# First modulation by quarters beside three open products, and the attention as interleaved streams

**Trace summary.** The page is one execution under the profiler, slowest core; times in us unless marked ns, Lnnn a source line. Parts: engine busy times, 40 slices in busy tenths (PEclk is TensorE's granted clock), DMA queues, the critical chain, the costliest instruction groups (busy, mean ns, idle before and its releaser), DMA issues.

```text
span 3270.2 us, 32921 instructions
## 1 busy us (share of the span) xinstructions
PE 2859.5 (87%) x12732; PEld 2298.8 (70%) x12732; DVE 2260.0 (69%) x3091; ACT 1352.1 (41%) x1676; POOL 136.4 (4%) x200
## 2 busy tenths in 40 slices
PE   0588979858899899999877998877998999999999
PEld 0466868736677777777656886665877788888887
DVE  6777578656699797777776667777555665556656
ACT  1333243323544444444445444444434444434443
POOL 0100010010000000000001001110000000000000
PEclk9999989978999999999998999988999999999999
DMA  9796466567567676777746886554654555555554
GB/s 360 289 343 243 169 226 214 169 210 288 202 241 250 233 257 238 258 262 267 262 166 219 313 292 215 199 175 163 226 218 154 193 181 184 189 181 189 184 181 154
DMA packets 140252, 732.22 MB, mean 224 GB/s; under 512 B 17408, under 2 KB 19264, under 8 KB 78784
## 3 DMA queue, kind: packets, MB, share of 16 engines
q1 hardware_dynamic: 73248, 505.05, 42.6%
q10 hardware_dynamic: 56416, 189.23, 17.1%
q0 software_dynamic: 10432, 35.83, 3.3%
HBM read 708.57 MB, written 21.47 MB: 223 GB/s over the span
## 4 chain that ended last, share of the span: by engine, by line
PE 65%; DVE 17%; DMA 9%; ACT 5%; issue 3%; POOL 1%; ACTq 0%; SPq 0%; DVEq 0%; POOLq 0%
PE psum L1714 19%; PE psum L1715 19%; PE psum L1716 19%; DVE w_lo L2293 4%; DVE mod_raw L2317 3%; PE psum L1706 3%; DMA raw<-w_ada 2%; DMA mod_raw<-w_ada 2%; ACT w_hi L2035 2%; PE psum L1805 1%; DVE ff_y L2293 1%; DVE raw L2317 1%; DVE mod_rest L2317 1%; DVE da_qk L2293 1%; DMA c_rows<-c 1%
## 5 line engine op out<-in xcount | busy, mean ns | idle before, releaser
L2293 DVE TENSOR_TENSOR w_lo<-raw,w_hi 128x1024 fp32r<-128x1024 f32 (+1 forms) x880 | 1070.3, 1223 | 622.8 <-ACT w_hi L2035 617.8
L2035 ACT ACTIVATE w_hi<-raw 128x1024 fp32r<-128x1024 f32 (+1 forms) x880 | 921.6, 1055 | 922.3 <-PE psum L1716 874.8
L1714 PE MATMUL psum<-w_hi,act_a_hi 128*128 128x512 f32 (+1 forms) x2016 | 834.4, 414 | 72.9 <-DVE w_lo L2293 50.4
L1715 PE MATMUL psum<-w_lo,act_a_hi 128*128 128x512 f32 (+1 forms) x2016 | 811.0, 402 | 0.0
L1716 PE MATMUL psum<-w_hi,act_a_lo 128*128 128x512 f32 (+1 forms) x2016 | 809.7, 402 | 0.0
L1714 PEld LDWEIGHTS psum<-w_hi,act_a_hi 128*128 128x128 f32 x2016 | 390.9, 194 | 169.5 <-DVE w_lo L2293 59.4
L1716 PEld LDWEIGHTS psum<-w_hi,act_a_lo 128*128 128x128 f32 x2016 | 390.1, 194 | 91.9
L1715 PEld LDWEIGHTS psum<-w_lo,act_a_hi 128*128 128x128 f32 x2016 | 391.6, 194 | 83.2
L1714 PE MATMUL psum<-w_hi,act_b_hi 128*128 128x512 f32 x640 | 264.1, 413 | 0.0
L1716 PE MATMUL psum<-w_hi,act_b_lo 128*128 128x512 f32 x640 | 256.9, 401 | 0.0
L1715 PE MATMUL psum<-w_lo,act_b_hi 128*128 128x512 f32 x640 | 256.9, 401 | 0.0
(11 more groups left out here) (435 smaller groups left out, 2788.9 us busy)
## 6 DMA issues: line engine op xcount, KB each, us to landing
raw<-w_ff SPq DMA_DIRECT2D x128, 1024.0 KB, 4.8
mod_raw<-w_mod ACTq DMA_DIRECT2D x192, 512.0 KB, 5.4
raw<-w_ffn_up SPq DMA_DIRECT2D x88, 1024.0 KB, 6.5
raw<-w_in SPq DMA_DIRECT2D x80, 1024.0 KB, 6.1
mod_raw<-w_ada ACTq DMA_DIRECT2D x128, 512.0 KB, 5.3
raw<-w_ffn_down SPq DMA_DIRECT2D x44, 1024.0 KB, 6.7
raw<-w_ada SPq DMA_DIRECT2D x32, 1024.0 KB, 5.8
raw<-w_in_moba SPq DMA_DIRECT2D x24, 1024.0 KB, 7.0
```

Source lines behind the costliest of these rows:

```text
L1714: e.matmul(out, act.hi[:, k0 + k, rows], hi[:, k, :], start=first and k == 0, stop=False)
L1715: e.matmul(out, act.hi[:, k0 + k, rows], lo[:, k, :], start=False, stop=False)
L2035: e.activation(hi, src, ACT.Copy).then_inc(s.w_hi, 1)
L2293: return e.tensor_tensor(out, a, b, op)
```

**Old kernel.**

| what | before |
|---|---|
| median of 3 runs | 3269.37 us (3262.74 to 3273.07) |
| the profiled execution, its own time | 3271.96 us |
| its span in the profile | 3270.2 us |
| busy, share of the span: TensorE (PE) | 2859.5 us, 87% |
| weight loads (PEld, beside PE) | 2298.8 us, 70% |
| VectorE (DVE) | 2260.0 us, 69% |
| ScalarE (ACT) | 1352.1 us, 41% |
| GpSimd (POOL) | 136.4 us, 4% |
| chain of work that ended last | PE 65%, DVE 17%, DMA 9%, ACT 5%, issue 3% |
| moved by DMA | 732.22 MB, mean 224 GB/s |
| mean granted clock of TensorE | 0.954 |

**Task.**

```python
# first block
mod = (silu(c) @ w_ada + b_ada)                  # six vectors of 2048
sh1, sc1, g1, sh2, sc2, g2 = split(mod, 6)
h = rms_norm(x, norm_mix) * (1.0 + sc1) + sh1
x = x + g1 * hybrid_mixer(h, w_in, w_out, ...)   # proj = h @ w_in: retention, RWKV and MoBA columns
...
# second block: differential attention, 8 heads, 256 rows against 512 keys
s = einsum('bhqd,bhkd->bhqk', q, k) * scale
p = softmax(s).reshape(B, 8, 2, Q_BLOCK, Lk)
a = p[:, :, 0] - lam * p[:, :, 1]
o = einsum('bhqk,bhkd->bqhd', a, v)
heads = rmsnorm(o, subln_w) * (1.0 - lam_init)
```

**Patch.**

`first_modulation` becomes the stream `first_quarters`: the tiles of `w_ada` come in an order of four quarters (four shift tiles, four scale tiles), through four slots of their own (`x_res`, the staging buffer and two of the later modulations' slots); after each quarter its features are normalized and split. `opened` holds three products open in six PSUM banks, and does a quarter of each as soon as a quarter of the features is there. Two spare banks are left until the third product is emptied. The later modulations wait until the last quarter is normalized, and the stream of the RWKV codes starts after the three products. The mask tables are loaded without a wait. In the attention the two row tiles are two streams of period 2 with semaphores and a buffer of probabilities each; the buffer `a_t` is shared, and the outputs of the heads are a third stream.

```diff
-    spare = Banks([psum[:, b, :] for b in range(4, 8)], never)
+    spare = Banks([psum[:, b, :] for b in range(6, 8)], never)
...
     def emptied(turn):
+        if turn == 2:
+            read = tick(s.pair_free[2])
+            spare.add([psum[:, 4, :], psum[:, 5, :]], read)
+            return read
         pairs.release(turn, tick(s.pair_free[turn]))
         return pairs.free[turn]
...
     def modulations():
+        while "mix_normed" not in tok:
+            yield
         for _ in range(MOD_SLOTS - 1):
             load_mod_rows()
...
-    W.add(ins["w_in_codes"], [0], k_full, RW_CODES)
-    W.add(ins["w_in_rkv"], range(3), k_full)
+    for k in k_full:
+        W.add(ins["w_in_codes"], [0], [k], RW_CODES)
+        W.add(ins["w_in_rkv"], range(2), [k])
+    W.add(ins["w_in_rkv"], [2], k_full)
...
+    def first_quarters():
+
+        slots = [x_res[:, 0, :], x_res[:, 1, :], park.staging[:, :, :, :].rearrange("p b t n -> p (b t n)"),
+                 m.mod_raw[:, 0:2, :].rearrange("p b n -> p (b n)")]
+        quarter = KT // 4
+        tiles = [(part, qd * quarter + n) for qd in range(4) for part in range(2) for n in range(quarter)]
+        source, landed, free = iter(tiles), deque(), [never for _ in slots]
...
+        for i, (part, k) in enumerate(tiles):
+            qd, n = k // quarter, i % len(slots)
+            if i % (2 * quarter) == 0:
+                turns = []
+                for pair in (2 * qd, 2 * qd + 1):
+                    step("norm_rows", out=places[pair], src=places[pair], rms=m.rms[:, 0, :], free=never, ready=[r])
+                    scaled = tick(s.norm_rows)
+                    bank, bank_free, turn = spare.take()
+                    turned = tick(s.norm_tr)
+                    step("norm_turn", rows=scaled, src=places[pair], bank=bank, free=bank_free, base_in=base_in)
+                    turns.append((pair, bank, turn, turned))
+            b = part * KT + k
+            free[n] = tick(s.ada_row)
+            step("ada_row", slot=slots[n], row=c_rows[:, :, :].rearrange("p h n -> p (h n)"),
+                 bias=mod_b["ada"][:, b:b + 1], dst=mod_cols[:, part, k:k + 1], landed=landed.popleft(),
+                 silu_in=silu_of["rows"], cols_in=cols_in)
+            load(n)
+            if i == quarter:
+                W.ahead()
+            if (i + 1) % (2 * quarter):
+                yield
+                if i % (2 * quarter) in (2, 5):
+                    yield
+                continue
+            ks = slice(qd * quarter, (qd + 1) * quarter)
+            step("mod_scale", dst=mod_cols[:, 1, ks], norm=col["norm_mix"][:, ks], last=free[n], plus=1.0)
+            tok["mix"] = tick(s.mod_col)
+            for pair, bank, turn, turned in turns:
+                ks = slice(PART_KT * pair, PART_KT * (pair + 1))
+                made, rounded, done = tick(s.norm_feat), tick(s.norm_hi), tick(s.norm_lo_v)
+                step("norm_features", bank=bank, turned=turned, mod=tok["mix"], free=never, feat=places[pair],
+                     scale=mod_cols[:, 1, ks], shift=mod_cols[:, 0, ks], made=made, hi=act_a.hi[:, ks, :],
+                     lo=act_a.lo[:, ks, :], act_free=never, rounded=rounded, on_pool=False)
+                spare.release(turn, made)
+                act_a.ready[pair] = done
+            tok[f"quarter{qd}"] = done
+            yield
...
+    quarters = stream(first_quarters(), 1)
+    need("quarter0")
     mods = stream(modulations(), 2)
-    normed_activation(rows, 0, "mix", act_a, None, [r])
...
-    rw_parked = [park.product(act_a, [proj_codes[1:, :]], 0, RW_CODES)]
...
-    stream(rwkv_codes(rw_parked[0]), 2, 1)
-    rw_parked += [park.product(act_a, [a[1:, :] for a in proj_rw], j * QC) for j in range(3)]
+    def opened(act, plans):
+
+
+        held = [pairs.take(), pairs.take(), (psum[:, 4:6, :], never, 2)]
+        n_parts = KT // PART_KT
+        for quarter in range(4):
+            need(f"quarter{quarter}")
+            for (banks, free, turn), (width, dst, c0) in zip(held, plans):
+                for part in range(quarter * n_parts // 4, (quarter + 1) * n_parts // 4):
+                    hi, lo, landed, at = W.take()
+                    for t in range(TT):
+                        step("products", t=t, out=banks[:, t, 0:width], act=act, k0=part * PART_KT, hi=hi, lo=lo,
+                             landed=landed, ready=act.ready[part], free=free, first=part == 0, last=part == n_parts - 1)
...
+                        advance()
+                if quarter == 3:
+                    epilogue, stored = park.to(dst, c0, width)
+                    epilogue(banks, done, turn)
+                    rw_parked.append(stored[0])
+                    if len(rw_parked) == 1:
+                        stream(rwkv_codes(rw_parked[0]), 2, 1)
+
+    rw_rows = [a[1:, :] for a in proj_rw]
+    opened(act_a, [(RW_CODES, [proj_codes[1:, :]], 0), (NW, rw_rows, 0), (NW, rw_rows, QC)])
+    rw_parked.append(park.product(act_a, rw_rows, 2 * QC))
...
+        def attend(t):
+
+            dv, da, dt = s.da_v[t], s.da_a[t], s.da_t[t]
             for h in range(DA_HEADS):
...
+                yield
+                for m_ in range(2):
...
+                    step("da_scores", t=t, m_=m_, q_t=q_t, k_t=k_t, bank=bank, free=free, prepared=prepared,
+                         prod=prod, v=v)
+                    spare.release(turn, e)
+                yield
+                v, d = base(dv, 4)
+                step("da_mix", t=t, e=e, v=v, lam_in=lam_in)
+                yield
+                while a_t_free[0] is None:
                     yield
...
+                step("da_probs_turn", t=t, bank=bank, free=free, d=d, turned=turned, a_t_free=a_t_free[0])
+                a_t_free[0] = None
+                spare.release(turn, c_a)
+                yield
...
+                step("da_values", t=t, bank=bank, free=free, c_a=c_a, vv=vv, prod=prod,
+                     on_free=tok[f"out{h - 1}"] if h >= 1 else never)
...
     stream(prepare, 3)
-    stream(attend, 1)
+    for t in range(TT):
+        stream(attend[t], 2, t)
+    stream(outputs, 2)
```

More of the change, by code:

```diff
@@ L132, in __init__ @@
         self.part_used = sem("part_used")
-        self.pair_free = [sem("pair_free0"), sem("pair_free1")]
+        self.pair_free = [sem(f"pair_free{n}") for n in range(3)]
         self.ada_row, self.mod_used = sem("ada_row_added"), sem("mod_row_added")
+        self.ada_in = [sem(f"ada_in{n}") for n in range(4)]
         self.mod_col = sem("mod_columns")
@@ L165, in __init__ @@
         self.prep_v, self.prep_a, self.prep_t = sem("prep_v"), sem("prep_a"), sem("prep_t")
-        self.da_v, self.da_a, self.da_t = sem("da_v"), sem("da_a"), sem("da_t")
+        self.da_v = [sem(f"da_v{t}") for t in range(TT)]
+        self.da_a = [sem(f"da_a{t}") for t in range(TT)]
+        self.da_t = [sem(f"da_t{t}") for t in range(TT)]
+        self.do_v, self.do_a, self.do_t = sem("da_out_v"), sem("da_out_a"), sem("da_out_t")
         self.pool_t, self.pool_a, self.pool_v = sem("pool_t"), sem("pool_a"), sem("pool_v")
@@ L225, in release, with add @@
         self.free[n] = point
+    def add(self, banks, point):
+        self.banks += banks
+        self.free += [point for _ in banks]
 class Act:
@@ L312, in taken, with ahead @@
         self.used += 1
+        self.ahead()
+    def ahead(self):
         while self.made < self.used + SPLIT_SLOTS - 1 and (self.blocks or self.loaded or self.block):
@@ L637, in __init__, with to @@
             self.n = 0
-        def product(self, act, dst, c0, width=NW, func=ACT.Copy):
+        def to(self, dst, c0, width=NW, func=ACT.Copy):
             b = self.n % 2
@@ L653, in epilogue, with product @@
                 stored.append(self.free[b][0])
+            return epilogue, stored
+        def product(self, act, dst, c0, width=NW, func=ACT.Copy):
+            epilogue, stored = self.to(dst, c0, width, func)
             product(act, KT, width, epilogue)
@@ L670, in plan_block, with load @@
     r = inverse_rms(0, summed)
+    def first_quarters():
[4 more added lines that the diff above has]
+        source, landed, free = iter(tiles), deque(), [never for _ in slots]
+        def load(n):
+            tile = next(source, None)
+            if tile is not None:
+                step("ada_load", n=n, slot=slots[n], src=w_ada[tile[0] * KT + tile[1]], free=free[n])
+                landed.append(tick(s.ada_in[n], 16))
+        for n in range(len(slots)):
+            load(n)
+        places = [rows[:, :, p * PART_KT * P:(p + 1) * PART_KT * P] for p in range(KT // PART_KT)]
+        for i, (part, k) in enumerate(tiles):
[14 more added lines that the diff above has]
+                 silu_in=silu_of["rows"], cols_in=cols_in)
+            load(n)
+            if i == quarter:
[18 more added lines that the diff above has]
+            yield
+        park.free = [[free[2]], [free[2]]]
+        for n in range(MOD_SLOTS):
+            mod_free[n] = free[3]
```

(143 more changed lines are left out.)

6 lines of the change are left out of this document (2 added, 4 removed).

**Estimate beforehand.** The prediction took the first modulation, with TensorE idle, to bound the start, and TensorE's waits for the softmax to bound the attention. From 3269 us it took 55 and 20 us, giving 3194 us, range 3155 to 3240.

**After the run.** New time over old: 0.9902, so faster.

| what | before | after |
|---|---|---|
| median | 3269.43 us (4 runs) | 3237.36 us (3232.13 to 3240.08, 4 runs) |
| ratio of the times | | 0.9902, 95% interval 0.9881 to 0.9923 |
| profiled execution, its own time | 3271.96 us | 3235.62 us |
| its span | 3270.2 us | 3233.8 us |
| busy: TensorE, VectorE, ScalarE | 2859.5, 2260.0, 1352.1 us | 2858.3, 2255.6, 1343.0 us |

A forecast was written before the change was run, and what follows sets the result against it.

The forecast's parts named there:

- The start: First modulation and first three products: third product ends near 173 us, 70 us earlier; worth 55 us after 15 us off.
- The give-back: After the start: some 24 later modulation steps move on and the recurrence starts about one product later; 15 us for both.
- TensorE's idle 107 us: First modulation: TensorE does nothing for 107 us while the DMA moves 363 GB/s; taken as what bounds the start.
- The attention: Attention softmax waits: the two halves' waits overlap, saving half of 45 us, little for the clock; 20 us.
- The side: Whole kernel, direction of the change: faster by over 0.3% at 0.90, within 0.3% at 0.04, slower at 0.06.

**Why the prediction was wrong.**

**The cause of the outcome.** The 32 us come from the attention: two interleaved row-tile streams leave TensorE fewer waits and a higher granted clock. With these streams alone the kernel took 3234.87 us (ratio 0.9912), with the new start alone 3267.10 us (ratio 1.0012), both against 3264.16 us.

**The start: the step that failed.** The prediction put the end of the third opened product (the second group of RWKV columns) near 245 us in the old kernel and near 173 us in the new one, took 15 us off the 70 us between them, and counted 55 us as gain. The old one was stored at 209.0 us already and the new one at 169.5 us, so the lead was 39.5 us, and nothing of it reached the end. That the new one agrees is in part luck: the first quarter's products began at 60.6 us and not near 40, the last quarter's at 150.1 us and not near 143, and what was left then took 19 us and not 30. The error in the old one is a matmul's price: the list of groups gives 402 ns from a matmul's start to its end, and I took that as the time for which one holds TensorE. The timeline of the kernel before shows starts every 0.23 us (start, duration, instruction):

```profile
147.53 0.40 PE L1714 MATMUL psum<-w_hi,act_a_hi 128*128 128x512 f32 x1
147.77 0.40 PE L1715 MATMUL psum<-w_lo,act_a_hi 128*128 128x512 f32 x1
148.01 0.40 PE L1716 MATMUL psum<-w_hi,act_a_lo 128*128 128x512 f32 x1
148.24 0.39 PE L1714 MATMUL psum<-w_hi,act_a_hi 128*128 128x512 f32 x1
```

So three products (192 matmuls at 0.233 us and 96 narrow ones of 448 columns, which start every 0.205 us in the same timeline) hold TensorE for some 64 us and not 111 us, and a quarter of them for 16 us and not 28. The page itself could have told it: its listed matmul groups add up to 4280 us, more than TensorE's busy time of 2859.5 us and more than the span. The Trainium skill (Perfetto Trace Analysis, Identifying the Most-Contended Engine) says that matmul busy time is not a good measure of how close a kernel is to its roofline, because matmuls are pipelined. That they are, the trace confirms: one lasts 402 ns, and the next starts 0.23 us after it.

**The give-back: mis-sized.** The prediction took 15 us for the modulation steps put off and the later RWKV chain. The whole lead of 39.5 us was given back. As I read the traces, the start runs at the pace of its transfers and of VectorE, not of TensorE; that pace is the same in both kernels. The windows up to the fourth product's store, before and then after (the columns are window, its us, busy PE, PEld, DVE, ACT, POOL, clock, DMA share, GB/s):

```profile
0.00:233.00 233.00, 103.03 (x434) 83.91 (x435) 166.24 (x196) 65.89 (x89) 17.27 (x29) 0.97 0.86 328
```
```profile
0.00:207.00 207.00, 107.30 (x436) 87.67 (x437) 145.66 (x170) 65.65 (x89) 10.87 (x24) 0.90 0.86 331
```

328 and 331 GB/s, a DMA share of 0.86 in both, and VectorE busy 71% and 70%. TensorE takes 107.3 us for 436 matmuls, where it took 103.0 us for 434, at a granted clock of 0.90 for 0.97. What differs most is what had been done by then. The modulation steps of 1024 columns in those two stretches, before (16 + 14) and after (15):

```profile
L2317 DVE CUSTOM_DVE_ANT_0 mod_raw<-mod_raw,c_rows,mod_b_ada x16: 1273/1279/1285, 127.8 to 190.0; 128x1024 f32<-128x1024 f32 x16
L2317 DVE CUSTOM_DVE_ANT_0 mod_raw<-mod_raw,c_rows x14: 1215/1224/1226, 195.0 to 232.3; 128x1024 f32<-128x1024 f32 x14
```
```profile
L2435 DVE CUSTOM_DVE_ANT_0 mod_raw<-mod_raw,c_rows,mod_b_ada x23: 1274/1284/2347, 32.5 to 205.9; 128x1024 f32<-128x1024 f32 x15, 128x2048 f32<-128x2048 f32 x8
```

Fifteen fewer, each with a load of 512 KB: 7.9 MB at 330 GB/s are 24 us of transfers, and 15 steps of 1.25 us are 19 us of VectorE, beside a lead of 26.4 us at the fourth product. The bytes say the same: 328 GB/s over 233 us are 76.4 MB, 331 over 207 us are 68.5 MB, and the 7.9 MB between them are those fifteen loads. When these steps were left in their old place in a kernel with the new start alone, the fourth product came 17.2 us later (225.2 for 208.0 us), with all 30 steps done, and the kernel took 3263.46 us, ratio 1.0006.

Where the lead goes can be read in part from single traces of the old kernel, the new one and six kernels with parts of the change. Of its 39.5 us the new kernel loses 13 between the third and the fourth product. There the steps of the RWKV codes have moved: that stretch takes 37.1 to 37.8 us in the four kernels with the new start, 36.7 us in the old kernel with its codes begun late, and 23.8 to 24.6 us in the three with the old start and early codes. Between the fourth product and the last retention product the four kernels with the new start take 438.0 to 448.6 us, and those three 429.7 to 432.1 us. From the first normalization of the feed-forward to the first stored product of the second block, the three kernels that put the modulation steps off take 1014.7 to 1018.3 us, and the five others 1002.8 to 1008.2 us: some 10 us are paid there.

With the steps in their old place about 8 us of lead over before were left at the fourth product (225.2 for 233.2 us). They were gone by the last retention product (448.6 us for that stretch). The later RWKV chain is the likely cause: starting its codes late in the old kernel, with nothing else changed, took 437.5 us for that stretch and cost 8 us by the ratio (1.0025), 5 by the medians. But the last retention product came no later in that trace than with early codes (666.9 for 665.1 to 667.8 us), so how much of the loss is the chain's stays open. A lead need not be lost, though: moving VectorE's wait for the norm behind the first seven tiles, beside the new start alone, brought the third product 6.5 us and the end 6.0 us forward, give or take 4 us.

**TensorE's idle 107 us** were the premise of it all. Filling them left 8 us of lead at the fourth product where no modulation step was put off, and none at the end: while TensorE stood idle the transfers, at a share of 0.94, were already working through the same list.

**The attention: right mechanism, size too small.** The prediction took half of 45 us of waits and little for the clock, 20 us. The list of waits that it read ended at 2200 us, some 90 us before the stage does; over the whole of it TensorE waited 65.6 us. With the interleaved streams and the old start 41.7 us were left, 24 us less, and the granted clock of the stage rose from 0.91 to 0.95 (0.96 in the full change, where the clock is worth 8 us of TensorE's busy time), for a gain of 29 us by the ratio. With the same new parts but one row tile after the other it waited 61.0 us for the probabilities again, the clock was at 0.91, and the kernel took 3260.91 us (ratio 1.0008), so the overlap is what does it.

**The side.** Faster, as forecast at 0.90; the range of 3155 to 3240 us had the time at its edge because the start was counted at 55 us and the attention at 20, where they are worth nothing and 29; the two errors offset each other in part.

**What to carry to other kernels.**

Before the idle time of one engine is counted as gain, look at what else is done by the same milestone: when a later product comes earlier while the GB/s and VectorE's busy share stay the same, count the steps that are missing by then, as here they were paid for later. Price a row of matmuls by the distance of their starts, not by their durations. Two chains of dependent short steps with waits between them can be worth interleaving even when the engine that waits is 80% busy: here its waits fell by 24 us, and its granted clock rose from 0.91 to 0.95.

**What the runs showed of the hardware.**

After an idle time of 13.1 us at the start of the second quarter, the matmuls of the changed kernel start every 0.43 us for a while, and then every 0.20 us (those of 448 columns):

```profile
91.41 1.97 PE L1822 MATMUL psum<-ident,rows_in 128*128 128x128 f32 x8 [13.10 <-DVE rows_in L2417]
...
93.60 0.63 PE L1831 MATMUL psum<-w_lo,act_a_hi 128*128 128x512 f32 x1
94.03 0.63 PE L1832 MATMUL psum<-w_hi,act_a_lo 128*128 128x512 f32 x1
94.45 0.63 PE L1830 MATMUL psum<-w_hi,act_a_hi 128*128 128x512 f32 x1
...
95.61 0.36 PE L1830 MATMUL psum<-w_hi,act_a_hi 128*128 128x448 f32 x1
95.81 0.36 PE L1831 MATMUL psum<-w_lo,act_a_hi 128*128 128x448 f32 x1
```

The granted clock is 0.50 in the first of these stretches and 0.98 behind it:

```profile
91.00:95.30 4.30, 3.89 (x13) 3.43 (x14) 4.30 (x8) 0.05 (x1) 0.00 (x0) 0.50 0.91 362
95.30:100.00 4.70, 4.70 (x24) 4.31 (x23) 4.70 (x5) 2.12 (x2) 0.00 (x0) 0.98 0.83 277
```

These are the levels of 1.2 and 2.4 GHz. The Trainium skill (TensorE: Matmul & The Clock Gate, "Wait — 56ns, not 53.3ns?") has 426.7 and 215.7 ns from start to start for 512 columns; the trace agrees with the first, and with the 0.23 us of the kernel before it has some 15 ns more than the second.

VectorE's queue is held by whatever stands first in it: placed ahead of the first tile of `w_ada`, the norm made it stand 22.9 us for ScalarE's sums, though a tile had been processed from 15.4 us on in the kernel before:

```profile
22.86 0.16 DVE L2423 TENSOR_REDUCE rms<-sums 128x2 f32<-128x8 f32 x1 [22.86 <-ACT psum L2169]
...
47.14 2.09 DVE L2411 TENSOR_TENSOR w_lo<-raw,w_hi 128x896 fp32r<-128x896 f32 x2 [10.06 <-ACT w_hi L2152]
```

The second of these rows is a wait of 10.1 us for the rounding of the first weights, which had been requested behind the tiles. The two waits are part of why the first quarter's products began at 60.6 us: in a kernel with the new start alone, moving the norm behind seven tiles let them begin at 55.3 us instead of 61.0.
